# Hybrid decoder block: raw x transposed as it lands, projected without the row factor, and the normed parts made during the first chunks

## The chip, the cores and the metric

One Trainium2 chip, one core. The metric is the time on the device in microseconds (us) of one launch of the whole block; lower is better. The kernel before takes 1638.94 us, the median of 3 runs (1638.53 to 1638.99).

## What is computed

The block has 256 tokens of width 2048, in float32. Cut to what matters here:

```python
def rmsnorm(x, g):
    return x * rsqrt(mean(x * x, axis=-1) + EPS) * g

xn = rmsnorm(h, mix_norm_g)
q_a, k_a, v_a, q_h, f_h, i_h, og_h, gate_logits = split(xn @ w_in)   # 1024, 256, 256, 4 x 1024, 4096 columns
o_a = sliding_window_sink_attention(q_a, k_a, v_a, sinks)
o_h = rmsnorm(hgrn2_recurrence(q_h, f_h, i_h, lb)) * silu(og_h)
h = h + (sigmoid(g0) * (o_a @ w_br_attn) + sigmoid(g1) * (o_h @ w_br_hgrn)) @ w_out
h = h + hierarchical_moe(rmsnorm(h, moe_norm_g))      # 32 experts, top-1 group, top-2 inside
return rmsnorm(h, final_norm_g)
```

The row factor `rsqrt(mean(x*x) + EPS)` is one number per token. It can be applied to x before the projection or to the rows of the result.

## The kernel before

The block is written engine by engine, each with its own list of instructions and semaphores between them; every engine works its list in the written order. Stages: a prelude (norm, transposes), three chunks of 512 columns of `w_in` (queries in two, keys and values in the third), eight heads, the branch projections, the output projection, the router, and the experts in 8 groups of 4.

**Products in parts.** A float32 product is made of three fp32r products: x and w are each split into a high part (a copy rounded to fp32r) and a low part (value minus high part), and `project` (L890 to L901) runs hi x hi, w_lo x x_hi and w_hi x x_lo for each of the two blocks of 128 tokens. Weights come in units of 4 k-tiles, 1 MB, through 4 buffers: a chunk is 4 units (`CU`), a unit 4 x 2 x 3 = 24 products of 128x512. For each unit SP's queue issues the load (L476) into `w_raw`, ScalarE makes `w_hi` (`split_hi`, L627 to L630), VectorE `w_lo` (`split_lo`, L1283 to L1287, which lies in the place of the raw unit), and PE waits for `lo_ready`. The splits run up to two units ahead of PE.

**The prelude.** SP loads x in two blocks of rows, 1 MB each, then `mix_norm_g` broadcast to all partitions (1 MB), the identity (`cst[:, 0:P]`), and the first units; the other constants follow behind the second unit. ScalarE takes the mean square of block 0 (L625), VectorE that of block 1 (L1254) and the inverse root (`rstd`, L1257 to L1272), then four `scalar_tensor_tensor` write the normed rows into `gates` (L1281). PE transposes them in four groups of 8 (`transpose_rows`, L863 to L875) into `levp`, a view of PSUM (four banks) that holds two groups. ScalarE copies a group to `act_hi` (L645), VectorE subtracts for `act_lo` (`xl`, L1290 to L1293). PE's loop over units (L903 on) waits for `xl_ready` in the first chunk. ScalarE copies a finished chunk from `pair` to `qa` or `kv` (L656).

**Places.** `act_lo` lies in the place of `resid` (x), `act_hi` in weight slot 6, which also takes the squares; `oT` is slot 7; `gates` is free until the first head's gates; `norm_g` is free between the norm and the heads.

**The end.** The expert loop takes 6 MB of weights for each expert through 8 slots; SP issues each load once PE has used up the slot (`quarter_used`, L508), and the first loads once the last units of the output projection are used.

Of the kernel before, what the change touches and what calls it, by code (L numbers as in the profile page):

```python
# [40 lines left out]
KS = 8  # L41
# [103 lines left out]
def hybrid_block(nc, x, w_in, attn_sinks, hgrn_lb_logits, hgrn_norm_g, w_br_attn, w_br_hgrn, w_out,  # L145
# [3 lines left out]
    with ctx:  # L149
# [109 lines left out]
        diag = norm_g[:, LEVELS * P:(LEVELS + 1) * P].rearrange("p (b t) -> p b t", b=TB)  # L259
        def level_pair(size):  # L260
# [15 lines left out]
        square_scratch = bank_o  # L276


        x_in = [sem(f"x_in{b}") for b in range(TB)]
        ms_done = sem("ms_done")  # L280
# [15 lines left out]
        xn_ready = sem("xn_ready")  # L296
# [169 lines left out]
        def _(sp):  # L466
            for b in range(TB):
                sp.dma_start(resid[:, b, :], x[0, b * P:(b + 1) * P, :]).then_inc(x_in[b], 16)
            sp.dma_start(norm_g[:, :], mix_norm_g[0:1, :].to_broadcast([P, D])).then_inc(g_in, 16)
            sp.dma_start(cst[:, 0:P], consts[:, 0:P]).then_inc(id_in, 16)  # L470

            for n in range(N_PRO):
                c, part = divmod(n, CU)
                if n >= UNITS:
                    sp.wait_ge(unit_used, n - UNITS + 1)
                sp.dma_start(w_raw[:, n % UNITS], w_in_k[:, part * KU:(part + 1) * KU, c * CH:(c + 1) * CH])\  # L476
                    .then_inc(unit_in[n % UNITS], 16)
                if n == 1:
                    sp.dma_start(cst[:, P:], consts[:, P:]).then_inc(c_in, 16)
# [128 lines left out]
        def _(act):  # L608
            for ahead in (ohT_done, cross_copied, mT_done, hidT_copied, ghT_copied, yg_act):
                act.sem_inc(ahead, ONE)  # L610
            def h_copy(c):

                act.wait_ge(tp_ready, 4 + c + 1)
                nc.scalar.activation(hT[c % 3], levp[:, 0:4, :], ACT.Copy).then_inc(tp_copied, 1)

            def h_copy_last(b):
                t = slice(b * P, (b + 1) * P)
                act.wait_ge(tp_ready, 4 + NC + b)
# [12 lines left out]

            act.dma_start(sinks[:, :], attn_sinks[0:1, :].to_broadcast([P, 2 * HEADS])).then_inc(c_in, 16)
# [4 lines left out]
            act.wait_ge(x_in[0], 16)  # L637
            mean_square(0, actT[:, 0:KS, :].rearrange("p a b -> p (a b)"), resid[:, 0, :], D, 0).then_inc(ms_done, 1)

            split_hi(0, 16)  # L640
            for g in range(4):
                if g == 2:
                    split_hi(1, 16)
                act.wait_ge(tp_ready, g + 1)
                nc.scalar.activation(act_hi[:, 4 * g:4 * g + 4, :],  # L645
                                     levp[:, 4 * (g % 2):4 * (g % 2) + 4, :], ACT.Copy).then_inc(tp_copied, 1)
# [4 lines left out]
            for n in range(2, N_PRO + 3):  # L651
                if n % CU == 2 and n > 2:
                    c = n // CU - 1
                    act.wait_ge(unit_used, c * CU + CU)
                    dst = qa[:, :, c * CH:(c + 1) * CH] if c < 2 else kv[:, :, :]
                    nc.scalar.activation(dst, pair[(c + 1) % 2][:, :, :], ACT.Copy, scale=DH ** -0.5 if c < 2 else 1.0)\  # L656
                        .then_inc(pair1_act if c != 1 else pair0_act, 1)
                if n == CU + 2:
# [200 lines left out]
        def _(pe):  # L859
# [3 lines left out]
            def transpose_rows(src, first):  # L863

                for g in range(4):
                    if g % 2 == 0:
                        pe.wait_ge(xn_ready, TB * (g // 2 + 1))
                    if first + g >= 2:
                        pe.wait_ge(xl_ready, first + g - 1)
                    for k in range(4):  # L870
                        for b in range(TB):
                            kk = 4 * g + k
                            last = nc.tensor.transpose(levp[:, 4 * (g % 2) + k, b * P:(b + 1) * P],  # L873
                                                       src[:, b, kk * P:(kk + 1) * P], ident)
                    last.then_inc(tp_ready, 1)  # L875

            pe.wait_ge(id_in, 16)
            transpose_rows(gates, 0)
# [24 lines left out]
            for n in range(N_PRO):  # L903
                c = n // CU
                if n == 2 * CU:
# [102 lines left out]
            for i in range(HEADS):  # L1008
                tasks, after = small_tasks(i)
                for u in range(HU):  # L1010
# [3 lines left out]
                    if u == CU:  # L1014
                        pe.wait_ge(pair1_act, i + 2)
                    wait_lo(pe, i, u)
# [42 lines left out]
            def h_transpose_chunk(c):  # L1059
                pe.wait_ge(hg_ready, c + 1)  # L1060
                pe.wait_ge(tp_copied, 4 + c)
# [6 lines left out]
            def h_transpose_last(b):  # L1068
                pe.wait_ge(hg_ready, NC + b)
                pe.wait_ge(tp_copied, 4 + NC - 1)  # L1070
# [31 lines left out]
            pe.wait_ge(tp_copied, 7)  # L1102
# [4 lines left out]
            pe.wait_ge(tp_copied, 4 + NC + 1)  # L1107
# [138 lines left out]
        def _(dve):  # L1246
# [27 lines left out]
            dve.wait_ge(x_in[1], 16)  # L1274
            link(mean_square_dve(1, actT[:, KS:KD, :].rearrange("p a b -> p (a b)"), resid[:, 1, :], 0))
            dve.wait_ge(ms_done, 1)
            dve.wait_ge(g_in, 16)
            rstd(stat[:, 0:2])
            for cols in (slice(0, D // 2), slice(D // 2, D)):
                for b in range(TB):  # L1280
                    nc.vector.scalar_tensor_tensor(gates[:, b, cols], resid[:, b, cols], stat[:, b:b + 1], norm_g[:, cols],  # L1281
                                                   ALU.mult, ALU.mult).then_inc(xn_ready, 1)
# [7 lines left out]
            def xl(g):  # L1290
                dve.wait_ge(tp_copied, g + 1)
                nc.vector.tensor_tensor(act_lo[:, 4 * g:4 * g + 4, :], levp[:, 4 * (g % 2):4 * (g % 2) + 4, :],
                                        act_hi[:, 4 * g:4 * g + 4, :].bitcast(F32), ALU.subtract).then_inc(xl_ready, 1)  # L1293

            dve.wait_ge(lb_in, 32)
# [5 lines left out]
            xl(0)  # L1301
            split_lo(1, 0)
            for g in range(1, 4):
                xl(g)
            split_lo(2, 1)
# [8 lines left out]
            for n in range(2, N_PRO + 2):  # L1314
                split_lo(n + 1, n)
            dve.wait_ge(lb_s, 3)
# [149 lines left out]
            for b in range(TB):  # L1466
                dve.wait_ge(x_in[b], 32)
# [182 lines left out]
            dve.wait_ge(ms_done, 2)  # L1650
# [28 lines left out]
```

## Time and profile before

| | |
|---|---|
| median of 3 runs | 1638.94 us |
| profiled execution, its own time | 1638.18 us |
| its span in the trace | 1636.3 us |
| PE busy | 1243.7 us, 76% |
| VectorE (DVE) busy | 574.3 us, 35% |
| ScalarE (ACT) busy | 372.9 us, 23% |
| HBM traffic | 527.25 MB, 322 GB/s over the span |
| mean granted TensorE clock | 0.907 |

The span is the profiled time from the first to the last instruction; some 2 us of the launch lie around it. All times in the rows are counted from the start of the span. A matmul is pipelined, so its duration in a row (0.39 us) is longer than the distance from one to the next. The granted clock has two levels, 1.00 (2.4 GHz) and 0.50 (1.2 GHz); a value between them is the mean over a stretch that holds both. Before the first change that the trace records, at about 20 us, the column shows 1.00 whatever was granted.

### The profile page before, as it was taken

What the parts mean: (1) busy time and instruction counts of PE and PEld (TensorE: products, weight loads), DVE (VectorE), ACT (ScalarE), POOL (GpSimd) and SP (SyncE); (2) the same over time, 40 slices, a digit from 0 to 9 for tenths busy, and PEclk for the clock granted to TensorE, in tenths of its full rate; (3) what the DMA queues carried; (4) which work ended last, traced back from release to release, by engine and by line L of the source; (5) the groups of instructions that cost most, each with busy time, mean ns of one, the idle gap of its engine ahead of it and who ended that gap; (6) DMA issues with size and microseconds to landing.
All of it is one profiled execution on the core that took longest, in us unless ns stands there. A gap on an engine that the chain in (4) does not pass through costs nothing.

```text
span 1636.3 us, 22600 instructions
## 1 busy us (share of the span) xinstructions
PE 1243.7 (76%) x9374; PEld 845.6 (52%) x9374; DVE 574.3 (35%) x970; ACT 372.9 (23%) x516; POOL 15.3 (1%) x49
## 2 busy tenths in 40 slices
PE   4999999999999999875755755755756756647644
PEld 4888888888888888742422422422422423314321
DVE  6447767677676655400200200201102002002004
ACT  4343444434444335310100100100100100000100
POOL 0000000000001000000000000000000000000000
PEclk9999999999999999997978977978987878889877
DMA  6565555555556577899999999999999999999994
GB/s 229 196 189 155 169 166 169 167 157 178 155 180 180 188 269 271 334 395 424 427 427 424 429 425 428 427 424 428 425 426 427 425 427 427 425 427 425 427 427 192
DMA packets 150208, 527.25 MB, mean 322 GB/s; under 512 B 11137, under 2 KB 76945, under 8 KB 116497
## 3 DMA queue, kind: packets, MB, share of 16 engines
q1 hardware_dynamic: 145136, 524.09, 81.5%
q10 hardware_dynamic: 5024, 2.49, 0.5%
q8 instruction: 34, 0.56, 0.1%
q14 instruction: 14, 0.11, 0.0%
HBM read 524.46 MB, written 2.10 MB: 322 GB/s over the span
## 4 chain that ended last, share of the span: by engine, by line
PE 52%; DMA 44%; DVE 2%; issue 1%; SPq 0%; ACT 0%; DVEq 0%; ACTq 0%
DMA wslot<-in_w 44%; PE pair L897 12%; PE pair L899 12%; PE pair L898 12%; PE pair L1164 7%; PE pair L1184 2%; PE four L1136 1%; PE four L1196 1%; PE four L979 1%; DMA norm_g<-in_mix_norm_g 1%; SPq L508 0%; PE four L949 0%; PE four L983 0%; PE four L967 0%; PE four L873 0%
## 5 line engine op out<-in xcount | busy, mean ns | idle before, releaser
L1164 PE MATMUL pair<-wslot,gates 128*32 128x256 f32 x4096 | 322.4, 484 | 260.6 <-DMA wslot<-in_w 260.6
L1164 PEld LDWEIGHTS pair<-wslot,gates 128*32 128x32 f32 x4096 | 175.4, 138 | 412.3 <-issue 373.0
L1286 DVE TENSOR_TENSOR w_lo<-wslot,w_hi 128x2048 fp32r<-128x2048 f32 x108 | 246.4, 2288 | 69.0 <-ACT w_hi L630 68.2
L897 PE MATMUL pair<-w_hi,act_hi 128*128 128x512 f32 x672 | 267.4, 398 | 0.0
L899 PE MATMUL pair<-w_hi,act_lo 128*128 128x512 f32 x672 | 262.6, 391 | 0.0
L898 PE MATMUL pair<-w_lo,act_hi 128*128 128x512 f32 x672 | 262.2, 390 | 0.0
L630 ACT ACTIVATE w_hi<-wslot 128x2048 fp32r<-128x2048 f32 x108 | 206.5, 1913 | 171.5 <-DMA wslot<-in_w_in 85.4
L1592 DVE SCALAR_TENSOR_TENSOR qa<-qa,pair 128x128 f32<-128x128 f32 x32 | 9.2, 288 | 612.2 <-ACT qa L825 612.2
L1184 PE MATMUL pair<-wslot,qa 128*32 128x512 f32 x1024 | 123.3, 611 | 34.0 <-ACT qa L827 19.3
L897 PEld LDWEIGHTS pair<-w_hi,act_hi 128*128 128x128 f32 x672 | 126.7, 189 | 27.2 <-issue 2.7
L899 PEld LDWEIGHTS pair<-w_hi,act_lo 128*128 128x128 f32 x672 | 126.6, 188 | 27.3
L898 PEld LDWEIGHTS pair<-w_lo,act_hi 128*128 128x128 f32 x672 | 126.8, 189 | 25.0
L825 ACT ACTIVATE qa<-pair 128x128 f32<-128x128 f32 x32 | 8.9, 277 | 519.9 <-PE pair L1164 519.9
L1596 DVE COPY gates<-pair 32x512 f32<-32x512 f32 x64 | 44.2, 691 | 172.6 <-PE pair L1184 171.7
L1184 PEld LDWEIGHTS pair<-wslot,qa 128*32 128x32 f32 x1024 | 32.3, 111 | 102.0 <-issue 66.4
L897 PE MATMUL pair<-w_hi,o_hi 128*128 128x512 f32 x192 | 75.5, 393 | 0.0
L898 PE MATMUL pair<-w_lo,o_hi 128*128 128x512 f32 x192 | 74.7, 389 | 0.0
L1136 PE MATMUL four<-qa,gates 128*128 128x128 f32 x512 | 62.8, 282 | 12.1 <-DVE qa L1563 12.1
L830 ACT ACTIVATE gates<-pair 32x512 f32<-32x512 f32 x64 | 37.5, 586 | 150.0 <-PE pair L1184 149.3
L1136 PEld LDWEIGHTS four<-qa,gates 128*128 128x128 f32 x512 | 59.8, 196 | 21.3 <-DVE resid L1602 17.4
L1196 PE MATMUL four<-gates,qa 128*128 128x512 f32 x128 | 56.8, 597 | 13.0 <-DVE gates L1596 13.0
L816 ACT ACTIVATE gates<-four 128x512 f32<-128x512 f32 x32 | 19.1, 597 | 142.9 <-PE four L1136 142.9
(213 smaller groups left out, 828.1 us busy)
## 6 DMA issues: line engine op xcount, KB each, us to landing
wslot<-in_w SPq DMA_DIRECT2D x192, 2048.0 KB, 32.2
wslot<-in_w_in SPq DMA_DIRECT2D x44, 1024.0 KB, 5.0
wslot<-in_w_in SPq DMA_DIRECT2D x128, 256.0 KB, 3.6
wslot<-in_w_out SPq DMA_DIRECT2D x16, 1024.0 KB, 5.0
wslot<-in_w_br_attn SPq DMA_DIRECT2D x8, 1024.0 KB, 5.0
wslot<-in_w_br_hgrn SPq DMA_DIRECT2D x8, 1024.0 KB, 5.0
resid<-in_x SPq DMA_DIRECT2D x4, 1024.0 KB, 7.6
result<-resid SPq DMA_DIRECT2D x4, 512.0 KB, 2.8
```

The source lines that it names most:

```text
L630: nc.scalar.activation(w_hi[u % UNITS][:, :, :], w_raw[:, u % UNITS], ACT.Copy).then_inc(hi_ready, 1)
L816: nc.scalar.activation(xg[:, 4 * j:4 * j + 4, :], four[:, j, :].rearrange("p (k n) -> p k n", n=P), ACT.Copy).then_inc(xg_copied, 1)
L830: nc.scalar.activation(yg[q * SL:(q + 1) * SL, c * CH:(c + 1) * CH], yp[c * SL:(c + 1) * SL, :], ACT.Copy).then_inc(yg_act, 1)
L897: nc.tensor.matmul(dst[:, b, :], xh, wh, start=(k == first), stop=False)
L898: nc.tensor.matmul(dst[:, b, :], xh, wl, start=False, stop=False)
L899: last = nc.tensor.matmul(dst[:, b, :], xl, wh, start=False, stop=(k == end - 1))
L1136: last = nc.tensor.matmul(flat4[:, k * P:(k + 1) * P], hn_k[:, b, k * P:(k + 1) * P], ghs[:, b, :], start=(b == 0), stop=(b == TB - 1))
L1164: last = nc.tensor.matmul(hp[c * SL:(c + 1) * SL, 0:2 * P], xg[:, kk, q * SL:(q + 1) * SL], wslot[:, at:other + 1:other - at, k * CH + c * ...
L1184: last = nc.tensor.matmul(yp[c * SL:(c + 1) * SL, :], ghT[:, k * SL:(k + 1) * SL], slot_w2(at)[:, k % 2, c * CH:(c + 1) * CH], start=(k == ...
L1196: nc.tensor.matmul(four[:, c, :], swT[:, b * P:(b + 1) * P], yg[:, c * CH:(c + 1) * CH], start=True, stop=True).then_inc(back_ready, 1)
L1286: nc.vector.tensor_tensor(w_lo[u % UNITS][:, :, :], w_raw[:, u % UNITS], w_hi[u % UNITS][:, :, :].bitcast(F32), ALU.subtract)\
L1596: nc.vector.tensor_copy(yg[q * SL:(q + 1) * SL, c * CH:(c + 1) * CH], yp[c * SL:(c + 1) * SL, :])\
```

## The change

x is loaded in four blocks of 512 columns, each ahead of the unit of weights that goes with it; the first unit comes in two halves. The broadcast of the norm weights is gone: 16 rows of 128 weights are loaded by ScalarE's queue and transposed once into `gT`, one column per k-tile. PE transposes raw x, group g + 1 in the middle of unit g. ScalarE and VectorE split it into `raw_hi` and `raw_lo` (in the place of `gates`), multiplying by the norm weight of the partition. The three chunks of queries, keys and values use these parts, and the row factor is applied when ScalarE copies the chunk to `qa` or `kv`, one block of tokens at a time, by `stat` (times the attention scale in columns 2 and 3). Both mean squares are taken on ScalarE behind the fourth unit. For the heads PE makes the row factors along the free axis (ones times a diagonal `row_factor`) behind unit 4, and VectorE and ScalarE make `act_hi` and `act_lo` from `raw_hi + raw_lo` times `factors` during units 6 to 13. Semaphore counts that began behind the four old copies are renumbered.

```diff
@@ sync (SP)
-            for b in range(TB):
-                sp.dma_start(resid[:, b, :], x[0, b * P:(b + 1) * P, :]).then_inc(x_in[b], 16)
-            sp.dma_start(norm_g[:, :], mix_norm_g[0:1, :].to_broadcast([P, D])).then_inc(g_in, 16)
             sp.dma_start(cst[:, 0:P], consts[:, 0:P]).then_inc(id_in, 16)
             for n in range(N_PRO):
                 c, part = divmod(n, CU)
+                if n < 4:
+                    sp.dma_start(resid[:, :, n * CH:(n + 1) * CH], x_cols[:, :, n * CH:(n + 1) * CH]).then_inc(xg_in[n], 16)
+                if n == 0:
+                    for h, there in enumerate((first_in, unit_in[0])):
+                        sp.dma_start(w_raw[:, 0, h * half:(h + 1) * half], w_in_k[:, h * half:(h + 1) * half, 0:CH])\
+                            .then_inc(there, 16)
+                    continue
...
-                if n == 1:
+                if n == UNITS - 1:
                     sp.dma_start(cst[:, P:], consts[:, P:]).then_inc(c_in, 16)
@@ scalar
+            act.dma_start(g_rows, mix_norm_g[0].rearrange("(k p) -> k p", p=P)).then_inc(g_in, 16)
...
+            def raw_split_hi(g):
+                act.wait_ge(xT_ready, g + 1)
+                act.wait_ge(gT_copied, 1)
+                for k in range(4 * g, 4 * g + 4):
+                    nc.scalar.activation(raw_hi[:, k, :], levp[:, k % 8, :], ACT.Copy, scale=gT[:, k:k + 1]).then_inc(raw_hi_ready, 1)
+            half = KU // 2
+            raw_split_hi(0)
+            act.wait_ge(first_in, 16)
+            nc.scalar.activation(w_hi[0][:, 0:half], w_raw[:, 0, 0:half], ACT.Copy).then_inc(first_hi, 1)
+            act.wait_ge(unit_in[0], 16)
+            nc.scalar.activation(w_hi[0][:, half:KU], w_raw[:, 0, half:KU], ACT.Copy).then_inc(hi_ready, 1)
+            for n in range(1, UNITS):
+                raw_split_hi(n)
+                split_hi(n, 16)
+            for b in range(TB):
+                mean_square(b, actT[:, b * KS:(b + 1) * KS, :].rearrange("p a b -> p (a b)"), resid[:, b, :], D, 0).then_inc(ms_done, 1)
...
-            for n in range(2, N_PRO + 3):
-                if n % CU == 2 and n > 2:
+            for n in range(UNITS, N_PRO + 3):
+                if n % CU == 2:
                     c = n // CU - 1
                     act.wait_ge(unit_used, c * CU + CU)
+                    act.wait_ge(xs_ready, 2)
+                    for b in range(TB):
...
+                        ins = nc.scalar.activation(dst, pair[(c + 1) % 2][:, b, :], ACT.Copy, scale=stat[:, at:at + 1])
...
                     split_hi(n, 16 * (n // UNITS + 1) if n < N_PRO else unit_loaded(0, n - N_PRO))
+                    if n > CU + 2 and n % 2 == 1:
+                        x_split_hi((n - CU - 3) // 2)
@@ tensor (PE)
+            nc.tensor.transpose(pair[0][:, 0, 0:KD], g_rows, ident[0:KD, 0:KD]).then_inc(gT_ready, 1)
+            def transpose_x(g):
+                pe.wait_ge(xg_in[g], 16)
+                if g >= 2:
+                    pe.wait_ge(raw_ready, g - 1)
+                for k in range(4 * g, 4 * g + 4):
+                    for b in range(TB):
+                        last = nc.tensor.transpose(levp[:, k % 8, b * P:(b + 1) * P], resid[:, b, k * P:(k + 1) * P], ident)
+                last.then_inc(xT_ready, 1)
+            transpose_x(0)
...
                 if n < CU:
-                    pe.wait_ge(xl_ready, n + 1)
-                pe.wait_ge(lo_ready, n + 1)
+                    pe.wait_ge(raw_ready, n + 1)
+                if n == 0:
+                    pe.wait_ge(first_lo, 1)
+                else:
+                    pe.wait_ge(lo_ready, n + 1)
                 for k in range((n % CU) * KU, (n % CU + 1) * KU):
-                    project(pair[(c + 1) % 2], n, k)
+                    if n == 0 and k == KU // 2:
+                        pe.wait_ge(lo_ready, 1)
+                    project(pair[(c + 1) % 2], n, k, raw_parts)
+                    if n < UNITS - 1 and k % KU == 1:
+                        transpose_x(n + 1)
+                if n == CU:
+                    pe.wait_ge(factor_set, 2)
...
+                    for b in range(TB):
+                        last = nc.tensor.matmul(factors[:, b * P:(b + 1) * P], cst[:, K_ONE:K_ONE + P], row_factor[:, b, :],
+                                                start=True, stop=True)
+                    last.then_inc(factors_ready, 1)
@@ vector
+            def raw_split_lo(g):
+                dve.wait_ge(gT_copied, 1)
+                for k in range(4 * g, 4 * g + 4):
+                    dve.wait_ge(raw_hi_ready, k - k % 2 + 2)
+                    ins = nc.vector.scalar_tensor_tensor(raw_lo[:, k, :], levp[:, k % 8, :], gT[:, k:k + 1], raw_hi[:, k, :].bitcast(F32),
+                                                         ALU.mult, ALU.subtract)
+                ins.then_inc(raw_ready, 1)
...
+            for n in range(1, UNITS):
+                raw_split_lo(n)
+                split_lo(n + 1, n)
...
+            dve.wait_ge(ms_done, TB)
+            rstd(stat[:, 0:2], xs_ready)
+            nc.vector.tensor_scalar(stat[:, 2:4], stat[:, 0:2], DH ** -0.5, None, ALU.mult).then_inc(xs_ready, 1)
+            for b in range(TB):
+                nc.vector.tensor_scalar(row_factor[:, b, :], ident, stat[:, b:b + 1], None, ALU.mult).then_inc(factor_set, 1)
+            split_lo(UNITS + 1, UNITS)
...
-            for n in range(2, N_PRO + 2):
+            for n in range(UNITS + 1, N_PRO + 2):
                 split_lo(n + 1, n)
+                g = (n - CU - 2) // 2
+                if n < CU + 2:
+                    continue
+                if n % 2 == 0:
+                    dve.wait_ge(raw_ready, 4)
+                    link(nc.vector.tensor_tensor(scaled[g % 2], raw_hi[:, 4 * g:4 * g + 4, :].bitcast(F32),
+                                                 raw_lo[:, 4 * g:4 * g + 4, :].bitcast(F32), ALU.add))
+                    dve.wait_ge(factors_ready, 1)
+                    nc.vector.tensor_tensor(scaled[g % 2], scaled[g % 2], bc(factors.unsqueeze(1), [P, 4, T]), ALU.mult)\
+                        .then_inc(scaled_ready, 1)
...
```

## Rows read from the trace of the kernel before

**Rows 1.** The page: the slices of busy tenths and the chain's shares by engine.

```profile
PE   4999999999999999875755755755756756647644
...
PE 52%; DMA 44%; DVE 2%; issue 1%; SPq 0%; ACT 0%; DVEq 0%; ACTq 0%
```

**Rows 2.** The chain in order of time: start us, length us, what.

```profile
1.62 10.65 DMA norm_g<-in_mix_norm_g
...
17.20 1.95 PE four L873 x8
```

**Rows 3.** Timeline of PE: start us, us, what, xcount, [idle before, releaser].

```profile
21.60 1.06 PE L873 MATMUL four<-cst,gates 128*128 128x128 f32 x8 [1.15 <-DVE act_lo L1292]
24.85 1.97 PE L873 MATMUL four<-cst,gates 128*128 128x128 f32 x8 [2.18 <-DVE act_lo L1292]
26.46 0.78 PE L897 MATMUL pair<-w_hi,act_hi 128*128 128x512 f32 x1
27.04 0.63 PE L898 MATMUL pair<-w_lo,act_hi 128*128 128x512 f32 x1
...
29.60 0.63 PE L898 MATMUL pair<-w_lo,act_hi 128*128 128x512 f32 x1
...
31.03 0.39 PE L897 MATMUL pair<-w_hi,act_hi 128*128 128x512 f32 x1
...
683.03 1.09 PE L1073 MATMUL four<-cst,gates 128*128 128x128 f32 x8
```

**Rows 4.** Timeline of ScalarE (ACT), the same columns.

```profile
3.64 1.28 ACT L625 ACT_TABLE_LOAD   x1 [3.64 <-issue]
5.74 1.91 ACT L625 ACTIVATE wslot<-resid 128x2048 f32<-128x2048 f32 x1 [0.82 <-DMA resid<-in_x]
...
19.18 1.02 ACT L645 ACTIVATE act_hi<-four 128x1024 fp32r<-128x1024 f32 x1 [1.87 <-PE four L873]
...
50.76 1.03 ACT L656 ACTIVATE qa<-pair 128x1024 f32<-128x1024 f32 x1 [4.44 <-PE pair L899]
...
72.52 1.03 ACT L656 ACTIVATE qa<-pair 128x1024 f32<-128x1024 f32 x1 [4.03 <-PE pair L899]
...
119.51 0.41 ACT L722 ACTIVATE wslot<-pair 128x256 f32<-128x256 f32 x1
119.77 0.42 ACT L724 ACTIVATE wslot<-pair 128x256 f32<-128x256 f32 x1
```

**Rows 5.** Timeline of SP's queue of DMA issues, the same columns.

```profile
2.09 0.65 SPq L470 DMA_DIRECT2D cst<-in_consts  x1
```

**Rows 6.** DMA issues of the first 30 us: count, size each, us from issue to landing.

```profile
sinks<-in_attn_sinks ACTq DMA_DIRECT2D x1, 8.0 KB, 8.4
```

**Rows 7.** Groups of instructions by line and shape: busy us, mean ns, idle before.

```profile
L669 ACT ACTIVATE act_hi<-wslot 128x1024 fp32r<-128x1024 f32 x2 | 2.1, 1060 | 0.1
...
L1425 DVE TENSOR_TENSOR act_lo<-wslot,act_hi 128x1024 fp32r<-128x1024 f32 x2 | 2.4, 1220 | 1.5 <-ACT act_hi L669 1.5
```

**Rows 8.** Timeline of VectorE (DVE): columns as in the other timelines.

```profile
12.40 0.17 DVE L1261 TENSOR_SCALAR stat<-stat 128x2 f32<-128x2 f32 x1 [0.88 <-DMA norm_g<-in_mix_norm_g]
...
14.38 0.16 DVE L1266 SCALAR_TENSOR_TENSOR stat<-small 128x2 f32<-128x2 f32 x1
...
41.17 2.29 DVE L1286 TENSOR_TENSOR w_lo<-wslot,w_hi 128x2048 fp32r<-128x2048 f32 x1 [3.44 <-ACT w_hi L630]
```

**Rows 9.** Timeline of PE in the expert loop, around its waits for weights.

```profile
981.11 3.66 PE L1164 MATMUL pair<-wslot,gates 128*32 128x256 f32 x64 [4.03 <-DMA wslot<-in_w]
...
990.96 1.92 PE L1184 MATMUL pair<-wslot,qa 128*32 128x512 f32 x16 [2.26 <-DMA wslot<-in_w]
...
1187.80 5.06 PE L1164 MATMUL pair<-wslot,gates 128*32 128x256 f32 x64 [3.27 <-DMA wslot<-in_w]
```

**Rows 10.** Table by stretch: busy us (instructions) of PE, PEld, DVE, ACT, POOL; clock, DMA share, GB/s.

```profile
3.00:4.00 1.00, 0.00 (x0) 0.00 (x0) 0.00 (x0) 0.36 (x1) 0.00 (x0) 1.00 1.00 410
...
991.00:993.00 2.00, 1.88 (x16) 0.37 (x16) 0.05 (x1) 0.05 (x1) 0.00 (x0) 1.00 1.00 426
...
1187.80:1189.80 2.00, 2.00 (x20) 1.09 (x24) 0.00 (x0) 0.00 (x0) 0.00 (x0) 0.50 1.02 426
```

More of the change, by code:

```diff
@@ L179, in hybrid_block @@
         w_raw = wslot[:, 0:UNITS, :].rearrange("p u (a k n) -> p u a k n", a=2, k=KU)[:, :, 0]
+        raw_at = nc.sbuf_base
         gates = sb("gates", [P, TB, 2 * D])
+        raw_hi = another_name("raw_hi", [P, KD, T], raw_at)
+        raw_lo = another_name("raw_lo", [P, KD, T], raw_at + KD * T * 4)
         norm_g = sb("norm_g", [P, D])
@@ L259, in hybrid_block @@
         diag = norm_g[:, LEVELS * P:(LEVELS + 1) * P].rearrange("p (b t) -> p b t", b=TB)
+        gT = norm_g[:, 0:KD]
+        g_rows = norm_g[0:KD, P:2 * P]
+        row_factor = norm_g[:, 2 * P:4 * P].rearrange("p (b t) -> p b t", b=TB)
+        scaled = [oT[:, 4 * n:4 * n + 4, :] for n in range(2)]
         def level_pair(size):
@@ L276, in hybrid_block @@
         square_scratch = bank_o
+        factors = bank_o[:, 0:T]
         x_in = [sem(f"x_in{b}") for b in range(TB)]
+        xg_in = [sem(f"xg_in{g}") for g in range(4)]
+        first_in = sem("first_in")
+        first_hi = sem("first_hi")
+        first_lo = sem("first_lo")
+        gT_ready = sem("gT_ready")
+        gT_copied = sem("gT_copied")
+        xT_ready = sem("xT_ready")
+        raw_hi_ready = sem("raw_hi_ready")
+        raw_ready = sem("raw_ready")
+        xs_ready = sem("xs_ready")
+        factor_set = sem("factor_set")
+        factors_ready = sem("factors_ready")
+        scaled_ready = sem("scaled_ready")
+        xh_ready = sem("xh_ready")
         ms_done = sem("ms_done")
@@ L636, in _ @@
                     .then_inc(lb_in, 16)
[L637 to L646, printed above, removed]
+            act.wait_ge(gT_ready, 1)
@@ L862, in _, with raw_parts @@
                 pe.sem_inc(ahead, ONE)
[L863 to L875, printed above, removed]
-            pe.wait_ge(id_in, 16)
-            transpose_rows(gates, 0)
+            pe.wait_ge(id_in, 16)
+            pe.wait_ge(g_in, 16)
+            nc.tensor.transpose(pair[0][:, 0, 0:KD], g_rows, ident[0:KD, 0:KD]).then_inc(gT_ready, 1)
[8 more added lines that the diff above has]
+            transpose_x(0)
+            def raw_parts(k, b):
+                t = slice(b * P, (b + 1) * P)
+                return raw_hi[:, k, t], raw_lo[:, k, t]
             def x_parts(k, b):
@@ L1015, in _ @@
                         pe.wait_ge(pair1_act, i + 2)
+                    if i == 0 and u < CU:
+                        pe.wait_ge(xl_ready, u + 1)
                     wait_lo(pe, i, u)
@@ L1060, in h_transpose_chunk @@
                 pe.wait_ge(hg_ready, c + 1)
-                pe.wait_ge(tp_copied, 4 + c)
+                if c:
+                    pe.wait_ge(tp_copied, c)
                 for k in range(4):
@@ L1271, in rstd @@
                         dve.wait_ge(done, 1)
[L1274 to L1282, printed above, removed]
             def split_lo(n, u):
@@ L1287, in split_lo @@
                     .then_inc(lo_ready, 1)
[L1290 to L1293, printed above, removed]
+            def raw_split_lo(g):
[5 more added lines that the diff above has]
+                ins.then_inc(raw_ready, 1)
+            half = KU // 2
+            raw_split_lo(0)
+            dve.wait_ge(first_hi, 1)
+            nc.vector.tensor_tensor(w_lo[0][:, 0:half], w_raw[:, 0, 0:half], w_hi[0][:, 0:half].bitcast(F32), ALU.subtract)\
+                .then_inc(first_lo, 1)
+            dve.wait_ge(hi_ready, 1)
+            nc.vector.tensor_tensor(w_lo[0][:, half:KU], w_raw[:, 0, half:KU], w_hi[0][:, half:KU].bitcast(F32), ALU.subtract)\
+                .then_inc(lo_ready, 1)
+            for n in range(1, UNITS):
+                raw_split_lo(n)
+                split_lo(n + 1, n)
             dve.wait_ge(lb_in, 32)
```

46 lines of the change are left out of this document (26 added, 20 removed).

## Prediction

> **What bounds the kernel now.** I read the page first. The chain that ended last is PE for 52% and the expert weights' DMA for 44% [rows 1]. These two shares belong to two stages. From about 26 us until the router at 681 us PE never rests (nines in the slices, and the list of waits has none of PE there); after that the expert loop waits for its weights, whose queue waits for PE to free a slot. The first expert loads are released by PE too (by units of the output projection), so a shift of PE's front in the first 50 us travels through both stages to the end. I count one microsecond won or lost there as one at the end.
>
> Then I read the chain in order of time and the timelines of the first 51 us. Nothing but the prelude stands ahead of the first product: the broadcast of the norm weights lands, the inverse root follows, then the normed rows, then 32 transposes in groups that wait for each other's copies [rows 2, 3]. The first product starts at 26.46 us. It runs at the low clock (the second starts at 27.04, the eighth at 29.60, 0.427 us apart; the thirteenth starts at 31.03, so twelve take 4.57). From one copy of a chunk to the next ScalarE counts 21.76 us for 96 products: 0.227 us each at full clock [rows 4]. The first chunk is over at about 50.7 us: there ScalarE starts the copy of `qa` for which it had waited [rows 4]. Between, PE is not idle once. So the kernel after is to be judged by one time: when does unit 4 start, against 50.7 us.
>
> **The change, part by part.** (a) *What goes.* The norm_g broadcast (1 MB), and the wait for mean square, root and normed rows ahead of the transposes. All of it stands before 26.46 us.
>
> (b) *The new start.* Ahead of x's first columns SP now issues only the identity (0.65 us), and the piece is 0.5 MB in place of 1 MB. Before, the first 1 MB was used at 5.74 us, and the DMA moves 410 GB/s ahead of that, so half of it saves about 1.25 us [rows 4, 5, 10]: 5.74 + 0.65 - 1.25 = 5.1 us. Eight transposes with their way to ScalarE took 17.20 to 19.18 = 2.0 us [rows 2, 4]: 7.1 us. ScalarE then makes `raw_hi` in four instructions of 128x256. The nearest ones from PSUM take 0.41 us and start 0.26 apart: 3 x 0.26 + 0.41 = 1.2 us (1.65 at most, if they don't overlap), 8.3 us. Then half of the first weights, 128x1024, 1.06 us on ScalarE and 1.22 us on VectorE [rows 4, 7]: first product at 10.6 us, that is 16 us earlier than now. `raw_lo`, four instructions on VectorE, is done while ScalarE splits the weights.
>
> The row of norm weights is fetched by ScalarE's queue, and every `raw_hi` needs it. No row shows how soon 16 rows of 512 B land there. Bounds: the queue's first transfer of before (`sinks`, 128 pieces) landed 8.4 us after its issue, some 9.6 us into the span; and from the other side nothing, if it lies behind the table load, which ends at 4.9 us [rows 4, 6], or 5.3 with one more issue ahead of it. I take about 5 us, hidden behind the load and x, since this transfer has an eighth of the pieces of `sinks`. The high end comes back as a rival. The Trainium skill (DMA: Bandwidth & Descriptors, Queues, rings and completion order) says that a DMA engine drains a packet of some 9 to 17 descriptors from one queue before it goes to the next. By it the row would wait for one small packet of the identity or one of x, not for all; the sum would stay as it is.
>
> (c) *The cycle of a unit.* This decides the case. In units 1 to 3 PE transposes the next 512 columns only after half of the present unit, and ScalarE's program has `raw_split_hi(n)` ahead of `split_hi(n)`. So the weights, though long landed, can't be split before the transposes. From the start of one unit to the start of the next: 12 products 2.72; 8 transposes at full clock 1.09 (the row of 8 at 683.03); way to ScalarE 0.15; `raw_hi` 1.2; weights hi 1.91; weights lo 2.29, with 0.05 of hand-over [rows 3, 4, 8]. Sum 9.4 us. PE has work for 5.44 + 1.09 = 6.5 us in it: it will idle 2.9 us ahead of each of units 1, 2 and 3. Before, it idled not at all here.
>
> Unit 0: 10.6 + 4.57 (its first twelve at the low clock, as before) + 1.09 + 0.15 + 1.2 + 1.91 + 2.3 = 21.8 us for unit 1. Unit 2 at 31.2, unit 3 at 40.6 us, with its weights hi done at 38.3.
>
> (d) *Unit 4.* Behind that ScalarE runs both mean squares: 1.91 us each and a read of the sum, 2.0 together, 42.3 us. VectorE waits for them with the whole of its queue behind: the inverse root (12.40 to 14.54, 2.15 us), one scaling 0.17, two `row_factor` of 128x128 (0.5 together, bounds 0.34 at the price of the tiny ones and 1.2 at that of 1024 columns), and only then `split_lo` of unit 4, 2.29 us [rows 4, 7, 8]: 47.4 us. ScalarE's own path (an exponential of 8 rows and weights 1.91) ends some 3 us before that. PE ends unit 3 at 46.0 and idles 1.4 us. Unit 4 starts at 47.4 against 50.7: -3.3 us.
>
> (e) *Beside other work.* The two matmuls of the row factors behind unit 4 add 2 x 0.14 = 0.3 us to PE (price of a transpose). The normed parts for the heads cost VectorE per two units 3 x 1.22 and ScalarE 1.02, beside 2 x 2.29 and 2 x 1.91, within 10.9 us of PE's work: nothing. VectorE's wait for `factors_ready` holds up `split_lo` of unit 7, due 11 us later: nothing; without the lead of two units it would be 2 us. The copies of `qa` and `kv` in two parts cost ScalarE some 0.1 us more, covered likewise; POOL's staging behind `kv` has 9 us until PE wants it. The 740 KB of constants move behind four units and land near 22 us, first wanted after 50. Nothing is lost either way, since DMA has megabytes queued all the while.
>
> (f) *The clock.* The sum so far is -3.3 + 0.3 = -3.0 us, with PE at full clock throughout. The rows speak against that. After a gap of 3.27 us in the expert loop the granted clock was 0.50, and 64 matmuls took 5.06 us in place of 3.66. After a gap of 2.26 us the clock stayed 1.00. In the prelude itself gaps of 1.15 and 2.18 us, with 1.06 us of work between, ended at the low clock: 8 transposes took 1.97 us in place of 1.06, and the first products followed at 0.427 us [rows 3, 9, 10]. My gaps of 2.9 us lie between 2.26 and 3.27, nearer to the one that fell. I take the fall. It costs 1.4 us a gap by the 64 matmuls; twelve products and eight transposes wholly at the low level would be 12 x 0.2 + 0.9 = 3.3. I take 1.9, nearer the first, as the clock came back within that burst, and twice, for units 1 and 2: +3.8. Ahead of unit 3 a fall is covered by the wait in (d) up to 1.4 us; I add 0.2 to 0.5 and for unit 4 nothing. Result: -3.0 + 3.8 + 0.2 = **+1.0 us**.
>
> The Trainium skill (TensorE: Matmul & The Clock Gate, What's actually happening) has the throttled state as the default and activity as what lifts it. By it the gaps cost more than their length, as the slower matmuls after 3.27 us show here; a reader who counts idle time alone stops at -3.0.
>
> **Sum.** The profiled execution took 1638.18 us (span 1636.3), 0.76 below the median of 1638.94. It would become 1639.2, and the median 1639.9 us. The measurement can tell about 0.2%, 3.3 us, from no change: the forecast is the same time, the 16 us of the earlier start used up in the gaps of the first chunk.
>
> **Rivals.** *The clock stays up.* For: the gap of 2.26 us kept it, and the first chunk's bursts are dense. Against: the gap of 3.27 us and the prelude of now. -3.0, so 1635.9 us; with 0.3 less a cycle and 0.6 at the start, by shorter copies, -4.5, 1634.4. Chance 0.20, half of it past the 3.3 us.
>
> *The norm row lands late (slower).* If it comes as late as `sinks`, at 9.6, `raw_hi` starts at 10.2 (transposing and copying it takes 0.6) in place of 7.1, and everything behind moves by 3.1: +4.1, 1643.0 us. It costs from a landing past 6.5 us and tells the kernel slower from 8.8. Against: an eighth of the pieces. Chance 0.10.
>
> *ScalarE loads tables twice.* The first function is now a copy, not a square. A second load (1.28 us) ahead of the squares would lie on the path of (d): +2.3, 1641.2 us. One load served copy, square, exponential and tanh before [rows 4]. Chance 0.05. The Trainium skill (ScalarE: Activation LUTs, Table sets: the hidden batching unit) has copy in every set; by it a load chosen for the copy alone need not hold the exponential.
>
> *The start is worth what it looks.* If ScalarE and VectorE kept ahead of PE, -16 + 3.3 (24 transposes now inside) + 0.3 = -12, 1626.5 us. The written order of (c) excludes it. Chance 0.03.
>
> **From cases to numbers.** The forecast's own case has 0.62, 1637.2 to 1643.0 us: low with falls of 1.4 (-3.0 + 2.8 = -0.2) and the shorter copies of the first rival (-1.5), high with falls of 3.3 (-3.0 + 6.6) and 0.5 uncovered ahead of unit 3; a tenth of it is past +3.3. Range over all: 1635.2 to 1643.0. Faster: 0.10 + 0.03 + 0.04 = 0.17; slower: 0.06 + 0.10 + 0.02 = 0.18; same 0.65.
>
> **What the profile will show.** First product at 10 to 11 us; idle of 2.7 to 3.1 us before units 1, 2 and 3, each ended by VectorE's `w_lo`; a granted clock of 0.50 behind at least two of them; ScalarE's second copy of chunk 0 later than 50 us; the squares and the root between the last weights of chunk 0 and unit 4; from unit 5 on no idle of PE until 681 us, and one table load. I am wrong if PE's idle there is under 2 us, if unit 4 starts before 47 us, or if the shift at unit 4 isn't the shift at the end.

## The result and the profile after

| | before | after |
|---|---|---|
| median (runs) | 1639.18 us (7) | 1644.25 us (7; 1642.08 to 1644.86) |
| ratio | | 1.0028, 95% interval 1.0018 to 1.0037 |
| profiled execution, its own time | 1638.18 us | 1644.10 us |
| span | 1636.3 us | 1642.3 us |

The changed kernel is slower by 5.1 us, 0.28%. The forecast was no change, 1639.9 us, with a range up to 1643.0. The page of the changed kernel, slices of PE and the chain's shares:

```profile
PE   6999999999999999875855745755756656647644
...
PE 54%; DMA 42%; DVE 2%; issue 1%; ACT 1%; SPq 0%; DVEq 0%; ACTq 0%
```

The first slice has gone from 4 to 6: PE starts earlier, as planned. Three slices of the later stages differ by a tenth from [rows 1]. The place of the loss is seen in PE's timeline (start, us, instruction, in brackets the idle time before it and what ended it):

```profile
5.54 1.97 PE L922 MATMUL four<-cst,resid 128*128 128x128 f32 x8 [1.05 <-DMA resid<-in_x]
11.46 0.77 PE L949 MATMUL pair<-w_hi,raw_hi 128*128 128x512 f32 x1 [3.96 <-DVE w_lo L1362]
15.96 1.03 PE L922 MATMUL four<-cst,resid 128*128 128x128 f32 x8
22.88 0.77 PE L949 MATMUL pair<-w_hi,raw_hi 128*128 128x512 f32 x1 [3.12 <-DVE w_lo L1347]
28.13 1.32 PE L922 MATMUL four<-cst,resid 128*128 128x128 f32 x8
35.34 0.59 PE L949 MATMUL pair<-w_hi,raw_hi 128*128 128x512 f32 x1 [3.12 <-DVE w_lo L1347]
39.75 1.04 PE L922 MATMUL four<-cst,resid 128*128 128x128 f32 x8
46.67 0.77 PE L949 MATMUL pair<-w_hi,raw_hi 128*128 128x512 f32 x1 [3.14 <-DVE w_lo L1347]
...
54.98 0.39 PE L949 MATMUL pair<-w_hi,raw_hi 128*128 128x512 f32 x1
...
60.43 0.60 PE L979 MATMUL four<-norm_g,cst 128*128 128x128 f32 x4
```

The first product runs at 11.46 us in place of 26.46 [rows 3]. Fifteen microseconds are won there. Then units 1, 2 and 3 (22.88, 35.34, 46.67) each start behind a gap of 3.1 us that VectorE's `w_lo` ends, and ahead of unit 4 (54.98) there is none. ScalarE shows the order that makes the gaps, and the ends of the chunks:

```profile
7.54 1.57 ACT L674 ACTIVATE raw_hi<-four,norm_g 128x256 fp32r<-128x256 f32 x4 [2.51 <-PE four L922]
8.98 1.07 ACT L678 ACTIVATE w_hi<-wslot 128x1024 fp32r<-128x1024 f32 x1
...
17.03 1.57 ACT L674 ACTIVATE raw_hi<-four,norm_g 128x256 fp32r<-128x256 f32 x4 [5.15 <-PE four L922]
18.47 1.93 ACT L658 ACTIVATE w_hi<-wslot 128x2048 fp32r<-128x2048 f32 x1
29.49 1.57 ACT L674 ACTIVATE raw_hi<-four,norm_g 128x256 fp32r<-128x256 f32 x4 [9.09 <-PE four L922]
...
40.82 1.57 ACT L674 ACTIVATE raw_hi<-four,norm_g 128x256 fp32r<-128x256 f32 x4 [7.96 <-PE four L922]
...
55.18 1.27 ACT L703 ACTIVATE qa<-pair,stat 128x512 f32<-128x512 f32 x2 [3.33 <-PE pair L951]
...
77.85 1.27 ACT L703 ACTIVATE qa<-pair,stat 128x512 f32<-128x512 f32 x2 [3.31 <-PE pair L951]
```

ScalarE idles 9.09 us, until 29.49, for the transposes of unit 2, and splits that unit's weights only afterwards. They had landed long before: in experiment 6 below, which loads in the same order, ScalarE takes them at 18.8 us. The copies of the finished chunks start at 55.18 and 77.85 us, against 50.76 and 72.52 [rows 4]: 4.4 us late after chunk 0, 5.3 after chunk 1. The whole time is 5.9 us longer in the profiled executions and 5.1 by the medians, so the shift of the first 80 us goes through to the end, within a microsecond.

The table by stretch (busy us of PE, PEld, DVE, ACT, POOL, then granted clock, DMA share, GB/s) tells what the gaps did to the clock:

```profile
22.88:28.13 5.25, 5.25 (x12) 3.99 (x13) 0.00 (x0) 0.00 (x0) 0.00 (x0) 0.50 0.63 237
...
35.34:39.75 4.41, 4.41 (x12) 3.40 (x13) 0.00 (x0) 0.00 (x0) 0.00 (x0) 0.61 0.30 112
...
46.67:52.60 5.93, 5.93 (x14) 4.67 (x15) 4.74 (x18) 5.18 (x5) 0.00 (x0) 0.50 0.21 81
52.60:55.20 2.60, 2.60 (x12) 2.13 (x12) 2.50 (x8) 0.02 (x1) 0.00 (x0) 1.00 0.00 0
```

Twelve products take 5.25 us in unit 1 and 4.41 in unit 2 (where the clock rose again after 3.7) in place of 2.72, and unit 3 has only 14 of its 24 products started by 52.6 us. VectorE at the start and at unit 4:

```profile
8.50 1.66 DVE L1355 SCALAR_TENSOR_TENSOR raw_lo<-four,norm_g,raw_hi 128x256 fp32r<-128x256 f32 x4 [8.37 <-ACT raw_hi L674]
10.09 1.23 DVE L1362 TENSOR_TENSOR w_lo<-wslot,w_hi 128x1024 fp32r<-128x1024 f32 x1
...
50.64 2.28 DVE L1347 TENSOR_TENSOR w_lo<-wslot,w_hi 128x2048 fp32r<-128x2048 f32 x1
```

`w_lo` of unit 4 is ready at 52.92 us, while PE works on unit 3 until 55.15: the path over squares and root does not end last.

### The profile page after: what moved, and what is told of

Same layout as the page of the kernel before. It is cut to its first block, busy times and chain, and to the rows that moved or that the text cites. A ratio compares the mean times of both kernels' runs of the same rounds, so it can differ in the third digit from the quotient of the medians.

```text
span 1642.3 us, 22677 instructions
## 1 busy us (share of the span) xinstructions
PE 1252.1 (76%) x9379; PEld 849.9 (52%) x9379; DVE 583.7 (36%) x992; ACT 382.0 (23%) x539; POOL 15.3 (1%) x49
## 4 chain that ended last, share of the span: by engine, by line
PE 54%; DMA 42%; DVE 2%; issue 1%; ACT 1%; SPq 0%; DVEq 0%; ACTq 0%
DMA wslot<-in_w 41%; PE pair L949 12%; PE pair L951 12%; PE pair L950 12%; PE pair L1234 7%; PE pair L1254 2%; PE four L1206 2%; PE four L1266 2%; PE four L1046 1%; DVE w_lo L1347 0%; SPq L536 0%; ACT w_hi L658 0%; PE four L1016 0%; PE four L1050 0%; PE four L922 0%
## 5 line engine op out<-in xcount | busy, mean ns | idle before, releaser
L949 PE MATMUL pair<-w_hi,act_hi 128*128 128x512 f32 x576 | 229.1, 398 | 0.0
L951 PE MATMUL pair<-w_hi,act_lo 128*128 128x512 f32 x576 | 224.7, 390 | 0.0
L950 PE MATMUL pair<-w_lo,act_hi 128*128 128x512 f32 x576 | 224.1, 389 | 0.0
L949 PEld LDWEIGHTS pair<-w_hi,act_hi 128*128 128x128 f32 x576 | 108.2, 188 | 23.4 <-issue 2.7
L951 PEld LDWEIGHTS pair<-w_hi,act_lo 128*128 128x128 f32 x576 | 108.1, 188 | 23.3
L950 PEld LDWEIGHTS pair<-w_lo,act_hi 128*128 128x128 f32 x576 | 108.4, 188 | 21.1
## 6 DMA issues: line engine op xcount, KB each, us to landing
resid<-in_x SPq DMA_DIRECT2D x4, 512.0 KB, 10.1
```

What stands on the lines that cost most here:

```text
L949: nc.tensor.matmul(dst[:, b, :], xh, wh, start=(k == first), stop=False)
L950: nc.tensor.matmul(dst[:, b, :], xh, wl, start=False, stop=False)
L951: last = nc.tensor.matmul(dst[:, b, :], xl, wh, start=False, stop=(k == end - 1))
```

## The experiments

The theory to be tested: the written order puts each unit's weights behind the transposes; that makes the gaps; and the gaps lower the clock, which costs time of its own. Each version was timed 5 to 11 times beside the kernel before, whose medians in the two sets (experiments 1 to 4, and 5 to 7) were 1639.05 and 1639.28 us; ratios are counted against them. A number read from a trace is that of one execution.

**1. The weights ahead of x in each unit.**

```diff
             for n in range(1, UNITS):
-                raw_split_hi(n)
                 split_hi(n, 16)
+                raw_split_hi(n)
...
             for n in range(1, UNITS):
-                raw_split_lo(n)
                 split_lo(n + 1, n)
+                raw_split_lo(n)
```

> The changed kernel with two lines swapped on ScalarE and two on VectorE: in units 1 to 3 the split of the weights comes ahead of the split of x. All work is kept. My theory: the gap of 3.12 us ahead of each of these units comes from the weights' split (1.93 + 2.29 us) standing behind PE's transposes. Swapped, only raw_hi and raw_lo (about 2.4 us) are left behind the transposes, against 2.7 us of products: gaps under 0.5 us for units 2 and 3, one of about 1 us for unit 1 (weights land late), the clock stays at 1.00, unit 3 ends near 40 us, then some 2.5 us of waiting for squares and root ahead of unit 4, which starts at 42 in place of 55 us. Time about 1631 us (1629 to 1635). Rival: x and the weights themselves land too late (3.4 MB by 14 us): gaps stay above 2 us and the time above 1640. Rival: the transposes among the products slow PE itself: the same.

1632.49 us, ratio 0.9960 (0.9946 to 0.9974). The list of what PE waited for in its first 110 us names for the products 3.95 us ahead of the first and one wait more:

```profile
PE pair L949 <- DVE w_lo L1347: 2.0, 1, 2.0
```

That one stands ahead of unit 4 (41.86 us). Ahead of units 1 to 3 the list has nothing (one of about 1 us was expected ahead of unit 1), and the same work takes 11.8 us less than in the changed kernel. So the gaps came from the order. Neither data that land late nor transposes among the products held PE there.

**2. The gaps filled with useless products.**

```diff
                     project(pair[(c + 1) % 2], n, k, raw_parts)
...
+                if n < UNITS - 1:
+                    for _ in range(13):
+                        nc.tensor.matmul(pair[0][:, 1, :], raw_hi[:, 0, 0:P], raw_hi[:, 0:2, :].rearrange("p a t -> p (a t)"), start=True, stop=True)
```

> The changed kernel with 13 products of 128x512 more (2.95 us at full clock) behind each of units 0, 1 and 2, into a bank that is free then; their result is not used. They lie in the gaps and shorten no wait. Theory: the granted clock fell through the gaps, and that cost 2.8 us in unit 1, 1.7 in unit 2 and 2.2 uncovered in unit 3. With PE busy the clock stays at 1.00: units 1 to 3 start at about 22.9, 32.5 and 42.1 us, unit 4 at 48.5 in place of 55.2; time 1637.5 us (1636.5 to 1639). Rival: the waits alone make the loss and the low clock is hidden beside them: 1644 us, no change.

1639.46 us, ratio 1.0002 (0.9993 to 1.0011). PE's timeline, the starts of units 1 to 4:

```profile
24.32 0.47 PE L949 MATMUL pair<-w_hi,raw_hi 128*128 128x512 f32 x1 [0.19 <-DVE w_lo L1350]
...
34.09 0.47 PE L949 MATMUL pair<-w_hi,raw_hi 128*128 128x512 f32 x1 [0.20 <-DVE w_lo L1350]
...
43.82 0.47 PE L949 MATMUL pair<-w_hi,raw_hi 128*128 128x512 f32 x1 [0.17 <-DVE w_lo L1350]
50.23 0.47 PE L949 MATMUL pair<-w_hi,raw_hi 128*128 128x512 f32 x1 [0.71 <-DVE w_lo L1350]
```

The waits on VectorE are as long as before, only with work in them; the products behind them run at full clock. 39 products for nothing make the kernel 4.8 us faster than the change alone. The expectation, 1637.5 us (1636.5 to 1639), asked for 2 us more. In the trace unit 4 starts 1.7 us later than expected: unit 0 took 12.6 us against 11.4 in the profile after (its first products stayed longer at the low clock) and began 0.2 later, and units 1 and 2 took 9.75 us each, from start to start, in place of 9.6. The Trainium skill (TensorE: Matmul & The Clock Gate, What's actually happening) has the throttled state as the default of TensorE and activity as what releases it. The trace agrees: behind 13 products more in each gap, the granted clock of units 1 to 3 was 1.00. That the activity need not be useful is what this run adds.

**3. Only the gap ahead of unit 3 filled**, with `if n == UNITS - 2:` in the condition above.

> The same 13 products, but only behind unit 2, in the gap ahead of unit 3. Theory of what the prediction missed: the clock's fall ahead of unit 3 (46.7 to 52.6 us at 0.50) made that unit 8.5 in place of 5.4 us long and outlasted the wait for squares and root that was to cover it, by 2.2 us. Filled, unit 3 ends near 52.1 us, unit 4 waits until 52.9 for its weights: time 1642 us (1641.3 to 1642.6). Rival, as the prediction had it: a fall there is covered but for 0.2 us, so 1644 us.

1642.48 us, ratio 1.0019 (1.0010 to 1.0028), the single runs between 1640.3 and 1644.8. Starts of units 3 and 4 on PE:

```profile
46.85 0.47 PE L949 MATMUL pair<-w_hi,raw_hi 128*128 128x512 f32 x1 [0.20 <-DVE w_lo L1350]
53.26 0.47 PE L949 MATMUL pair<-w_hi,raw_hi 128*128 128x512 f32 x1 [0.69 <-DVE w_lo L1350]
```

By the medians 1.8 us of the loss belong to this one fall, but the intervals of the two ratios overlap (1.0010 to 1.0028 here, 1.0018 to 1.0037 for the change alone) and the runs spread more than 1.8 us, so the profile carries this: unit 3 starts 0.2 us later than in the profile after and unit 4 1.7 us earlier, and from start to start unit 3 takes 6.4 us in place of 8.3. Unit 4 now waits 0.69 us for its weights, which stand behind squares and root. Counted from the time when the next product would have started (52.41 us), the wait is 0.85: so much, and not 1.4 us, would have covered a fall.

**4. The transposes first in each unit.**

```diff
+                if n < UNITS - 1:
+                    transpose_x(n + 1)
                 for k in range((n % CU) * KU, (n % CU + 1) * KU):
...
-                    if n < UNITS - 1 and k % KU == 1:
-                        transpose_x(n + 1)
```

> The changed kernel with the 8 transposes of the next columns ahead of a unit's products in place of half way through them; the order on ScalarE and VectorE is as in the changed kernel. Theory: the chain behind the transposes (raw_hi 1.57, weights 1.93, 2.29 and hand-overs, 6 us) then lies beside 5.4 us of products instead of 2.7: gaps of about 0.5 us ahead of units 1 to 3, clock at 1.00, unit 3 ends near 40 us, unit 4 starts near 41.5; time about 1630.5 us (1629 to 1635). Rival: x's columns aren't there so early (1 MB less has landed by then) and PE waits for them instead, most in unit 0: above 1638 us.

1630.36 us, ratio 0.9950 (0.9936 to 0.9964). PE waits once more for x, which holds up unit 0 (its first product is at 13.73 us, 2.3 later than in the changed kernel), but hardly afterwards:

```profile
12.14 1.94 PE L922 MATMUL four<-cst,resid 128*128 128x128 f32 x8 [4.51 <-DMA resid<-in_x]
...
34.90 0.47 PE L949 MATMUL pair<-w_hi,raw_hi 128*128 128x512 f32 x1 [0.42 <-DVE w_lo L1347]
41.30 0.47 PE L949 MATMUL pair<-w_hi,raw_hi 128*128 128x512 f32 x1 [0.70 <-DVE w_lo L1347]
```

With the chain beside 24 products in place of 12 the gaps are 0.4 us, although ScalarE and VectorE keep the order of the change. It is the distance from the transposes to the end of the unit that counted, from either side. The rival had half a point: the second piece of x is used only at 12.14 us.

**5. Experiment 1 with the squares in ScalarE's idle time.**

```diff
             for n in range(1, UNITS):
                 split_hi(n, 16)
+                if n >= UNITS - TB:
+                    b = n - (UNITS - TB)
+                    for g in range(4):
+                        act.wait_ge(xg_in[g], 16)
+                    mean_square(b, ...).then_inc(ms_done, 1)
                 raw_split_hi(n)
-            for b in range(TB):
-                mean_square(b, ...).then_inc(ms_done, 1)
```

> The kernel with the weights split first (the first experiment), and ScalarE's two mean squares moved from behind unit 3's splits into its idle time of 3.2 us behind the weights' splits of units 2 and 3. Theory: there the wait for squares and root was all that was left ahead of unit 4 (2.04 us, unit 3 ending at 39.8). Moved, the root is ready before unit 3 ends: no wait ahead of unit 4, 2.0 us less, time 1630.4 us (1629.6 to 1631.2). Rival: the squares now delay raw_hi and the waits move to units 2 and 3: 1632.5, no change.

1628.95 us, ratio 0.9936 (0.9922 to 0.9949), somewhat below the expected range. ScalarE's copies of the third chunk, and with them PE's end of it, in the first experiment and in this one:

```profile
86.60 1.27 ACT L703 ACTIVATE kv<-pair,stat 128x512 f32<-128x512 f32 x2 [2.40 <-PE pair L951]
```

```profile
84.50 1.27 ACT L706 ACTIVATE kv<-pair,stat 128x512 f32<-128x512 f32 x2 [1.88 <-PE pair L954]
```

2.1 us, as expected from the wait of 2.04 us; the medians, of five runs each, lie 3.5 us apart, the profiled executions 1.8. The 1.4 us more that the medians show were not explained. The wait ahead of unit 4 is gone, one of 0.55 us is left ahead of unit 1, and from there PE has no gap:

```profile
20.88 0.50 PE L952 MATMUL pair<-w_hi,raw_hi 128*128 128x512 f32 x1 [0.55 <-DVE raw_lo L1358]
```

This is the fastest version, 10.3 us or 0.64% below the kernel before.

**6. The same, with PE kept busy ahead of the first product.**

```diff
             transpose_x(0)
+            for _ in range(16):
+                nc.tensor.transpose(pair[0][:, 1, 0:P], ident, ident)
```

> As the kernel with weights first and squares early, with 16 transposes of the identity more on PE (into a bank that is free then, never read) between the transposes of x's first columns and the first product, where PE idles 3.95 us. Theory: the first products run at the low clock because PE idled before them; with PE busy from about 5.7 us on, the clock rises before or soon after the first product at 11.6 us. Twelve products then take 2.7 to 3.5 us in place of 4.5 to 5.3: 1.5 to 2.5 us less than without, 1628.4 us (1627.5 to 1629.5). Rival: transposes don't lift the clock, or units 1 and 2 are late anyway because their data land late (weights of unit 1 at 14.9 us): 1630.4, no change.

1630.92 us, ratio 0.9946 (0.9932 to 0.9960): 2.0 us slower than without, 1.8 in the profiled executions. PE's timeline and one row of the table by stretch:

```profile
11.44 0.47 PE L954 MATMUL pair<-w_hi,raw_hi 128*128 128x512 f32 x1 [0.54 <-DVE w_lo L1367]
...
14.26 1.03 PE L925 MATMUL four<-cst,resid 128*128 128x128 f32 x8
...
20.64 0.50 PE L954 MATMUL pair<-w_hi,raw_hi 128*128 128x512 f32 x1 [2.59 <-DVE raw_lo L1360]
```

```profile
20.00:24.00 4.00, 3.36 (x9) 2.65 (x10) 2.87 (x3) 2.63 (x3) 0.00 (x0) 0.63 1.04 402
```

The clock was up from the first product on (twelve in 2.8 us, from 11.44 to 14.26, against 4.8 in experiment 5), so transposes alone lifted it here. But unit 1 starts at 20.64 us here and at 20.88 in experiment 5: its weights reach ScalarE at 14.8 to 15.0 us, and then the splits of weights and x follow on ScalarE and VectorE, of which `raw_lo` ends last. The faster unit 0 only opened a gap of 2.59 us, and behind it the clock was low: from the third product of unit 1 (21.35 us) to the tenth (24.34) they start 0.43 us apart, and unit 1 paid for it. The second rival held, with a price that neither theory had named.

**7. The changed kernel with only the squares moved**, behind the weights' splits of units 1 and 2.

```diff
                 raw_split_hi(n)
                 split_hi(n, 16)
+                if n < UNITS - 1:
+                    b = n - 1
...
+                    mean_square(b, ...).then_inc(ms_done, 1)
```

> The changed kernel with nothing but the two mean squares moved, into ScalarE's idle time behind the weights' splits of units 1 and 2. The prediction had the path over squares and root as what ends last ahead of unit 4 (47.4 us against 46.0 for PE), so 1.4 us would be won. Theory now: unit 3 runs at the low clock and ends after that path, so PE's own work ends last there and the move is worth nothing: 1644 us (1643 to 1644.9).

1644.43 us, ratio 1.0029 (1.0019 to 1.0039): nothing won. The weights of unit 4 and ScalarE's copy of chunk 0:

```profile
50.42 2.28 DVE L1350 TENSOR_TENSOR w_lo<-wslot,w_hi 128x2048 fp32r<-128x2048 f32 x1
...
54.65 1.27 ACT L706 ACTIVATE qa<-pair,stat 128x512 f32<-128x512 f32 x2 [2.73 <-PE pair L954]
```

`w_lo` of unit 4 is ready at 52.70 us and PE works on unit 3 until 54.62, so PE ends last here as in the changed kernel, and the path over the squares is not what holds unit 4. The test is weaker than it was meant to be. VectorE waited for the squares 2.08 us in experiment 1, but 0.78 in the changed kernel:

```profile
36.79 0.17 DVE L1331 TENSOR_SCALAR stat<-stat 128x2 f32<-128x2 f32 x1 [2.08 <-ACT wslot L653]
```

```profile
48.01 0.17 DVE L1331 TENSOR_SCALAR stat<-stat 128x2 f32<-128x2 f32 x1 [0.78 <-ACT wslot L653]
```

From the start of unit 3 to `w_lo` of unit 4 the changed kernel takes 6.25 us and this one 5.39. So 0.9 us, and not 1.4, is the most that the move could have won.

The trace shows one thing more, which the expectation did not ask for. The gaps are those of the changed kernel (3.11, 3.13 and 3.15 us), but what they cost is dealt out otherwise:

```profile
23.67:28.03 4.36, 4.36 (x13) 3.42 (x14) 0.00 (x0) 0.00 (x0) 0.00 (x0) 0.62 0.59 217
34.94:40.20 5.26, 5.26 (x13) 4.00 (x14) 0.00 (x0) 0.00 (x0) 0.00 (x0) 0.50 0.22 83
```

Here unit 1 has the short fall and unit 2 the long one, the other way round than in the changed kernel, and unit 3 takes 7.1 us from start to start, where it took 8.3. So equal gaps ahead of equal work cost 1.5 us or 2.7 in the two traces, and no part of the edit explains it.

## Why the prediction missed, step by step

The forecast was no change; the time went up by 5.1 us and lies 1.2 us outside the range. Up to unit 3 the course of events was as described, and its sizes were not; ahead of unit 4 the forecast had PE waiting for squares and root, and there PE's own work ended last. At the second `qa` copy the forecast stood at +1.0 us and the trace at +5.3. The missing 4.3 us:

| step | forecast | measured | difference |
|---|---|---|---|
| (b) first product | 10.6 us | 11.46 us | +0.9 |
| (c) unit 0, from first product to unit 1 | 11.2 | 11.4 | +0.2 |
| (c) cycle at full clock, units 1 and 2 | 9.4 each | 9.75 each (experiment 2) | +0.7 |
| (f) falls ahead of units 1, 2, 3 | 1.9, 1.9, 0.2 | 2.7, 1.6, 1.9 | +2.2 |
| (d) unit 3 to unit 4 without a fall | 6.8 | 6.4 (experiment 3) | -0.4 |
| (e) chunk 1 | 0.3 | 0.9 | +0.6 |

The differences add up to 4.2. The last 0.1 is in the start: the forecast set unit 4 against 50.7 us, when ScalarE's copy starts, but in the timeline of PE before unit 4 itself starts a little earlier:

```profile
50.56 0.39 PE L897 MATMUL pair<-w_hi,act_hi 128*128 128x512 f32 x1
```

For units 1 and 2 in (f) the stretch from a unit's first product to ScalarE's `raw_hi` is taken: 22.88 to 29.49 = 6.6 and 35.34 to 40.82 = 5.5 us, against 3.9 at full clock in experiment 2 (24.32 to 28.24, 34.09 to 37.98). For unit 3 it is what reached unit 4: 46.67 to 54.98 = 8.3 us, against 6.4 in experiment 3.

**(f), the clock.** This is the step that failed, in one term: the fall ahead of unit 3, 1.7 of the missing 4.3 us. The fall itself was read rightly from the gap of 3.27 us in the expert loop [rows 9, 10]; all three gaps were followed by 0.50. But "ahead of unit 3 a fall is covered by the wait in (d) up to 1.4 us; I add 0.2" was wrong in both of its sizes. It took 1.9 us as the price of every fall, and the one ahead of unit 3 cost 2.8 (8.3 us against 5.6 for the 24 products at full clock in experiment 3, 46.85 to 52.41); it took 1.4 us as the cover, and that measured 0.85. The difference, 1.9 us in place of 0.2, reached unit 4. That unit 3 is a burst of 24 products and not of 12 is not the reason: unit 1, with 12, paid 2.7, and unit 3 of experiment 7 paid 1.6. What a fall costs varies between 1.5 and 2.8 us from gap to gap and from execution to execution; what decides it was not found. Experiment 3 gives 1.8 us back by this gap alone, experiment 2 4.8 us by all three. That the path over the squares, which (d) had as what ends last, ended first is read from the profile after (52.92 against 55.15 us).

**(b), the start.** x came at 5.5 us in place of 5.1. `raw_hi` takes 1.57 us, within the 1.2 to 1.65 given, and the weights' split starts 1.44 us after it (7.54 to 8.98) in place of 1.2. Another 0.14 lies between the end of `w_lo` (11.32) and the first product, and the rest are hand-overs. `raw_lo` was hidden as assumed, with nothing to spare: VectorE turns to `w_lo` at 10.09 us, 0.04 after ScalarE has made the first half of `w_hi` (8.98 + 1.07).

**(c), the gaps.** 3.12, 3.12 and 3.14 us against 2.9, each ended by `w_lo` as said; the cycle is longer by the same 0.24 us of `raw_hi`, and 0.1 more. Experiments 1 and 4 show the reason from two sides.

**(e).** The two products for the row factors appear as four instructions (0.60 us in all), not at the price of a transpose; with the slower start of the product behind them they add 0.45 us in place of 0.3. The larger part of the miss is a term that the sum left out: two small transposes (8x128, for `lbT`) stand in chunk 0 before, at 44.74 us, and in chunk 1 now, at 66.42, where they add 0.4. The rest of (e) held: PE has no gap in chunks 1 and 2, and VectorE's and ScalarE's parts for the heads fit beside.

**The rivals.** The norm row landed 3.0 us after its issue, not 8.4, and there is one table load. The clock did not stay up. The rival of the full gain failed for the reason given: the order. With that order changed it is not so far off: experiment 5 wins 10.3 of its 12 us.

**The range.** Its high end had the falls of units 1 and 2 at 3.3 us each and that of unit 3 at 0.5, together 7.1, and every other term at its middle. The falls measured 6.2 together, 0.9 inside that end. The misses of (b), (c) and (e), 0.9 + 0.9 + 0.6 us, all had the same sign, and against the 0.4 that (d) gave back they carried the time over it.

## What to carry to other kernels

When an early start is bought with work that is interleaved later, follow one period of the new loop on every engine in the written order, and ask which piece of ready work stands behind a wait that it does not need. Then price a gap by the low clock behind it as well as by its length. Here equal gaps of 3.1 us were each followed by a fall that cost 1.5 to 2.8 us more, so a wait that is to cover a fall must be compared with the dearest one. An engine made faster ahead of a fixed arrival only moves its idle time, and here the idle time cost more than the work.

## What was not expected of the hardware

- Useless products can pay: 39 of them gave 4.8 us back; they shortened no wait.
- Gaps of 2.04 us (experiment 1, at 41.86 us; its row of the table by stretch follows) and 2.26 us [rows 9] left the clock up, those of 2.59 (experiment 6) and 3.1 us did not. These are single traces, and the length does not decide alone: in the prelude before, gaps of 1.15 and 2.18 us with 1.06 us of work between them ended at the low clock [rows 3].

```profile
41.00:45.00 4.00, 3.14 (x14) 2.65 (x15) 3.90 (x8) 2.94 (x4) 0.00 (x0) 1.00 0.73 257
```

- The first loads ran thinner than the same queue before. The mean over the first 14 us was 250 GB/s and 3.51 MB had moved; pieces of x, 512 KB each, took 10.1 us from issue to landing (median of four), where the sum had taken 410 GB/s from the first piece on. DMA issues of the first 14 us in the profile after:

```profile
DMA packets 2211, 3.51 MB, mean 250 GB/s; under 512 B 287, under 2 KB 575, under 8 KB 2211
...
resid<-in_x SPq DMA_DIRECT2D x4, 512.0 KB, 10.1
...
norm_g<-in_mix_norm_g ACTq DMA_DIRECT2D x1, 8.0 KB, 3.0
```

The same 14 us of the kernel before, with x in rows of 8 KB, moved 293 GB/s:

```profile
0.00:14.00 14.00, 0.00 (x0) 0.00 (x0) 3.64 (x12) 3.29 (x3) 0.20 (x4) 1.00 0.80 293
```

Whether the smaller rows or the order of the issues did it was not tried.
